# Four Strassen pairs in each mix of a two-layer hybrid decoder trunk, x kept in HBM meanwhile, feed-forward items in another order

## What was changed

In each mix the chunks rq0 and rk0, rg0 and rg1, gs0 and gs1, gr0 and gr1 are taken as pairs (rk, rg, gs, gr) of seven products each. The sums of the left operand for them are made at the start of the mix (`S_sum`, `S_hi`, `S_lo`) from a scaled copy of the transposed x. x itself is stored to HBM then, its place in SBUF serves as one more slot for raw weights, and x is loaded again (`x_in`) ahead of the output projection. The list of the mix is in another order, and so are the feed-forward items, whose order may now differ between the layers (both layers have the same lists); a pair may begin with product 1 or 5, and a sum on VectorE waits until the readers of the quarter that it overwrites are through. Units are split whole, 128x2048, in both kernels. The rest of the diff makes tables depend on the layer (`AT[l]`, `ITEMS[l]`, `DOWNS[l, f]`).

```diff
 SCHEDULE = """
-mk0.1+xt0 mk1.0+xt1 mk1.1 sq1.0 sq0.0 sq1.1 sq0.1 mv0.0 sqt skv.0 mv0.1 skt mv1.0 s0 mv1.1 mv_out e0 s1 rq0.0 mkt rq0.1 pt0 rk0.0 pv0 e1 rv0.0 s2 rk0.1 rot pt1 rv0.1 pv1 rv1.0 e2 s3 rv1.1 rqt rg0.0 pt2 e3 rg0.1 pv2 pt3 gs0.0 rkt rg1.0 rs rg1.1 pv3 gs1.0 st gs0.1 ro gs1.1 us0.0 us1.0 re us1.1 us0.1 rt mq1.0 mq0.0 mv_in mq1.1 mq0.1 gr0.0 mqt mkT_in gr0.1 gr1.0 ms ur0.0 gr1.1 me ur1.0 mn ur0.1 ur1.1 mpt gm0.0 gm0.1 gm1.0 mpv gm1.1 um1.0 um0.0 um0.1 mg0 um1.1 wo0.0 mg1 wo1.0 wo0.1 wo1.1+yt0
+mk0.1+xt0 mk1.0+xt1 mk1.1 skv.0 sq0.0 S_sum sq1.0 S_hi S_lo mkt sq1.1 sq0.1 skt mv0.0 sqt rk:5 mv0.1 s0 mv1.0 s1 e0 rk:1 rk:3 pt0 rk:6 mv1.1 mv_out rk:2 pv0 rk:7 e1 rv0.0 s2 rk:4 rg:5 rot pt1 rg:1 rqt pv1 rv0.1 e2 s3 rv1.0 e3 rg:3 pt2 rg:6 rv1.1 rkt rg:7 pv2 rg:2 rg:4 pt3 gs:5 rs gs:1 pv3 gs:3 gs:6 st gs:2 gs:7 us0.0 gs:4 ro us0.1 us1.0 mq1.0 us1.1 re mq1.1 mq0.0 mq0.1 gr:5 mqt gr:3 gr:1 rt mkT_in gr:6 gm0.0 gr:7 gr:2 gr:4 mv_in ms me ur0.0 mn x_in ur0.1 gm0.1 ur1.0 mpt gm1.0 ur1.1 mpv um0.0 um0.1 gm1.1 um1.0 mg0 um1.1 wo0.0 mg1 wo1.0 wo0.1 wo1.1+yt0
 """.split()
 
 PAIR_OF, STEPS = {}, []
...
-FFN_ORDER = {1: """
-u0.0 u0.1 u1.0 g0 u1.1 d0 g1 p0:5 p0:1 p0:3 p0:6 d1 p0:2 p0:7 p1:5 p0:4 g3 p1:3 p1:1 g2 d3 p1:6 p1:2 p1:7 p2:5 d2 p1:4 g5 p2:3 p2:1 g4 p2:6 d5 p2:2 p2:7 p3:5 d4 p2:4 g7 p3:1 p3:3 p3:6 g6 d7 p3:7 p3:2 p3:4 d6 g9 u10.0 g8 u10.1 d9 d8 g10 mix d10
-""".split(), 2: """
-u0.0 u0.1 u1.0 g0 u1.1 d0 p0:5 p0:1 g1 p0:3 u4.0 p0:6 u4.1 p0:2 p0:7 d1 p0:4 p1:5 g3 p1:1 p1:3 d3 g4 p1:6 g2 p1:2 d4 p1:7 p2:5 p1:4 d2 g6 p2:1 g5 p2:3 p2:6 p2:2 d6 p2:7 p3:5 d5 g8 p2:4 p3:3 p3:1 g7 p3:6 d8 p3:2 p3:7 d7 g10 p3:4 d10 g9 d9
+FFN_ORDER = {(0, 1): """
+u0.0 u0.1 u1.0 g0 u1.1 d0 g1 p0:5 p0:1 p0:3 p0:6 d1 p0:2 p0:7 p1:5 p0:4 g3 p1:3 p1:1 g2 d3 p1:6 p1:2 p1:7 p2:5 d2 g5 p1:4 p2:3 p2:1 g4 p2:6 p2:2 d5 p2:7 p3:5 p2:4 p3:3 g7 p3:1 d4 p3:6 d7 p3:7 g6 p3:2 p3:4 d6 u10.0 g9 u10.1 g8 d9 d8 g10 mix d10
+""".split(), (0, 2): """
+u0.0 u0.1 u1.0 g0 u1.1 d0 p0:5 p0:1 g1 p0:3 p0:6 u4.0 u4.1 p0:7 d1 p0:2 p0:4 p1:5 g4 p1:1 p1:3 g3 d4 p1:6 g2 p1:2 p1:7 p2:5 d3 p1:4 d2 g5 p2:1 g6 p2:3 p2:6 p2:2 d5 p2:7 p3:5 d6 p2:4 g8 p3:3 p3:1 g7 p3:6 p3:2 d8 p3:7 d7 g10 p3:4 d10 g9 d9
+""".split(), (1, 1): """
+u0.0 u0.1 u1.0 g0 u1.1 d0 g1 p0:5 p0:1 p0:3 p0:6 d1 p0:2 p0:7 p1:5 p0:4 g3 p1:3 p1:1 g2 d3 p1:6 p1:2 p1:7 p2:5 d2 g5 p1:4 p2:3 p2:1 g4 p2:6 p2:2 d5 p2:7 p3:5 p2:4 p3:3 g7 p3:1 d4 p3:6 d7 p3:7 g6 p3:2 p3:4 d6 u10.0 g9 u10.1 g8 d9 d8 g10 mix d10
+""".split(), (1, 2): """
+u0.0 u0.1 u1.0 g0 u1.1 d0 p0:5 p0:1 g1 p0:3 p0:6 u4.0 u4.1 p0:7 d1 p0:2 p0:4 p1:5 g4 p1:1 p1:3 g3 d4 p1:6 g2 p1:2 p1:7 p2:5 d3 p1:4 d2 g5 p2:1 g6 p2:3 p2:6 p2:2 d5 p2:7 p3:5 d6 p2:4 g8 p3:3 p3:1 g7 p3:6 p3:2 d8 p3:7 d7 g10 p3:4 d10 g9 d9
 """.split()}
+S_AFTER = {(0, 1): (1, 2, 3), (0, 2): (0, 1, 2), (1, 1): (0, 1, 2), (1, 2): (0, 1, 2)}
 
 
 WEIGHT = {1: "11", 5: "12", 3: "22", 6: "12", 7: "22", 4: "12", 2: "21"}
 SUMS = {5: "11", 6: "22", 7: "12", 4: "21"}
-NEEDS = {5: ("12", "11"), 3: ("22",), 2: ("21",)}
 SUM_EARLY = {7: 1}
-LAST_USE = {"11": 1, "12": 4, "21": 2, "22": 7}
-ADDED = {(1, 0): (7, 4), (1, 1): (6, 7, 4), (1, 2): (7, 4), (1, 3): (6, 7, 4), (2, 0): (7, 4), (2, 1): (6, 7, 4), (2, 2): (6, 7, 4), (2, 3): (6, 7, 4)}
+LAST_USE = {"11": (5, 1), "12": (4,), "21": (2,), "22": (7,)}
+ADDED = {(0, 'gr'): (7,), (0, 'gs'): (7, 4), (0, 'rg'): (7, 4), (0, 'rk'): (6, 7, 4), (1, 0): (7, 4), (1, 1): (6, 7, 4), (1, 2): (7, 4), (1, 3): (6, 7, 4), (2, 0): (6, 7, 4), (2, 1): (6, 7), (2, 2): (6, 7, 4), (2, 3): (6, 7, 4)}
+
+
+def needs(l, pair, m):
+
+    first = 1 if AT[l][(*pair, 1)] < AT[l][(*pair, 5)] else 5
+    if m == first:
+        return ("12", "11") if m == 5 else ("11",)
+    return {5: ("12",), 3: ("22",), 2: ("21",)}.get(m, ())
 
 
 def added(pair):
     return ADDED[pair[1:3]]
 
 
-def ffn_steps(f):
+def ffn_steps(l, f):
 
     def step(t):
...
+S_STEPS = {(l, f): [ITEMS[l][AT[l]["up", f, 0, 0] + n] for n in S_AFTER[l, f]] for l in range(DEPTH) for f in (1, 2)}
+AFTER_PAIRS = {(l, f): AT[l]["prod", f, len(PAIRS[f]) - 1, 4] for l in range(DEPTH) for f in (1, 2)}
...
-                until = there(LAST_USE[q])
+            for q in needs(l, item[:3], m):
+                until = max(there(p) for p in LAST_USE[q])
                 for p in SUMS:
                     if p not in added(item) and SUMS[p] == q:
                         until = max(until, sum_at[l, item[:3], p])
                 parts.append((quarter_unit(f, k, q), (l, item[:3], q), until))
-            if m in added(item):
-                users = [p for p in WEIGHT if WEIGHT[p] == WEIGHT[m] and AT["prod", f, k, p] < o % NI]
-                behind = [l * NI + AT["prod", f, k, p] for p in users]
+            if m in SUMS:
...
                         act.wait_ge(rstd_ready, l * 3 + 2)
+                    if kind == "sq" and PAIRS[0]:
+                        act.wait_ge(S_lo_split, 2 * sums_no(l, 0) + 2)
...
                                 act.wait_ge(msq_ready, l * 3 * TT + 2 * TT)
-                                act.dma_start(x_kept, raw_x[:, :]).then_inc(x_stored, 16)
+                                act.dma_start(x_kept, x[:, :, :].rearrange("p t d -> p (t d)")).then_inc(x_stored, 16)
...
-                        act.dma_start(raw_x[:, :], x_kept).then_inc(x_back, 16)
+                        act.dma_start(x[:, :, :].rearrange("p t d -> p (t d)"), x_kept).then_inc(x_back, 16)
...
                     dve.wait_ge(raw_loaded[to[0]], 16 * to[1])
                     dve.wait_ge(raw_loaded[plus[0]], 16 * plus[1])
+                    if sum_behind[o // NI, pair, m]:
+                        dve.wait_ge(weights_made, sum_behind[o // NI, pair, m])
                     nc.vector.tensor_tensor(raw_slot(to[0]), raw_slot(to[0]), raw_slot(plus[0]), ALU.add).then_inc(weights_made, 1)
```

## The computation

```python
for l in range(2):
    x = x + 0.5 * swiglu(rmsnorm(x, norm_ffn1[l]), ffn1_w1[l], ffn1_w3[l], ffn1_w2[l])
    h = rmsnorm(x, norm_mix[l])
    rq, rk, rv, rg, sq, sk, sv, mq, gl = jnp.split(h @ w_in[l], SPLIT_POINTS, axis=-1)
    ret = rmsnorm(retention(rq, rk, rv), ret_gn[l]) * silu(rg)
    swa = sliding_window_attention(sq, sk, sv, swa_sinks[l])
    mk, mv = jnp.split(rmsnorm(mem, norm_mem[l]) @ w_mem_kv[l], 2, axis=-1)
    mo = memory_attention(mq, mk, mv)
    gates = sigmoid(gl.reshape(B, S, 3, 1024))
    merged = (gates[:, :, 0] * (ret @ w_up_ret[l]) + gates[:, :, 1] * (swa @ w_up_swa[l])
              + gates[:, :, 2] * (mo @ w_up_mem[l]))
    x = x + merged @ w_o[l]
    x = x + 0.5 * swiglu(rmsnorm(x, norm_ffn2[l]), ffn2_w1[l], ffn2_w3[l], ffn2_w2[l])
return rmsnorm(x, norm_final)
```

## Baseline

| what | value |
|---|---|
| time, median of 3 runs | 1488.12 us (1487.14 to 1488.65) |
| the profiled execution's own time | 1486.64 us |
| its span, granted TensorE clock | 1484.7 us, 0.996 |
| TensorE matmuls busy | 1460.1 us (98%) |
| VectorE busy | 989.4 us (67%) |
| ScalarE busy | 873.4 us (59%) |
| DMA | 319.34 MB, mean 215 GB/s |
| chain that ended last | PE 92%, DVE 2%, DMA 2%, ACT 2% |
| quarter added by an accumulating DMA, issue to landing | 9.9 to 12.1 us (median, 1 MB) |

### Profiler output for the unedited kernel

One profiled execution on the slowest core, in us unless ns is written; L12 is line 12 of the kernel. 1 busy time (PEld: TensorE's weight loads), 2 busy tenths in 40 slices (PEclk: granted clock), 3 DMA queues, 4 the chain that ended last, 5 costly groups with the idle time before them and its releaser, 6 DMA issues.

```text
span 1484.7 us, 17181 instructions
## 1 busy us (share of the span) xinstructions
PE 1460.1 (98%) x6934; PEld 1210.0 (81%) x6934; DVE 989.4 (67%) x874; ACT 873.4 (59%) x1034; POOL 92.8 (6%) x109
## 2 busy tenths in 40 slices
PE   8999999999999999999999999999999999999997
PEld 5887888888888878888788878888888888788886
DVE  6998753663463658888789976545545455688885
ACT  6676655655444437576567665556645444476673
POOL 0000000220000000000000000003200000000000
PEclk9999999999999999999999999999999999999999
DMA  9899755644454546799939887455434644659991
GB/s 371 251 276 248 258 181 175 222 142 142 142 205 184 178 168 266 250 284 295 322 116 288 270 218 282 160 176 206 157 124 161 226 143 170 261 180 287 295 280 42
DMA packets 46493, 319.34 MB, mean 215 GB/s; under 512 B 5232, under 2 KB 5872, under 8 KB 8528
## 3 DMA queue, kind: packets, MB, share of 16 engines
q1 hardware_dynamic: 37392, 259.54, 47.0%
q0 software_dynamic: 6320, 44.96, 15.4%
q10 hardware_dynamic: 2704, 13.76, 2.5%
HBM read 312.99 MB, written 5.24 MB: 214 GB/s over the span
## 4 chain that ended last, share of the span: by engine, by line
PE 92%; DVE 2%; DMA 2%; ACT 2%; issue 1%; SPq 0%; POOLq 0%; POOL 0%; ACTq 0%
PE bank L741 28%; PE bank L743 28%; PE bank L742 27%; PE bank L797 4%; DVE w_lo L1532 1%; PE bank L972 1%; PE bank L1073 1%; PE bank L1055 1%; PE bank L946 1%; DMA raw_b<-in_stream 1%; ACT w_hi L1145 1%; PE bank L958 1%; DMA raw<-in_stream 1%; PE bank L970 0%; SPq L602 0%
## 5 line engine op out<-in xcount | busy, mean ns | idle before, releaser
L1532 DVE TENSOR_TENSOR w_lo<-raw,w_hi 128x2048 fp32r<-128x2048 f32 x179 | 414.0, 2313 | 382.7 <-ACT w_hi L1145 382.5
L1145 ACT ACTIVATE w_hi<-raw 128x2048 fp32r<-128x2048 f32 x179 | 342.4, 1913 | 269.8 <-PE bank L743 257.0
L741 PE MATMUL bank<-w_hi,hT_lo 128*128 128x512 f32 (+1 forms) x876 | 345.0, 394 | 4.2 <-DVE act_a L1596 3.4
L743 PE MATMUL bank<-w_lo,hT_hi 128*128 128x512 f32 (+1 forms) x876 | 338.3, 386 | 0.0
L742 PE MATMUL bank<-w_hi,hT_hi 128*128 128x512 f32 (+1 forms) x876 | 337.7, 385 | 0.0
L741 PEld LDWEIGHTS bank<-w_hi,hT_lo 128*128 128x128 f32 x876 | 164.7, 188 | 41.2 <-issue 5.1
L743 PEld LDWEIGHTS bank<-w_lo,hT_hi 128*128 128x128 f32 x876 | 164.5, 188 | 33.9
L742 PEld LDWEIGHTS bank<-w_hi,hT_hi 128*128 128x128 f32 x876 | 164.8, 188 | 30.9
L741 PE MATMUL bank<-w_hi,bT_lo 128*128 128x512 f32 x320 | 126.1, 394 | 0.0
L743 PE MATMUL bank<-w_lo,bT_hi 128*128 128x512 f32 x320 | 124.7, 390 | 0.0
L742 PE MATMUL bank<-w_hi,bT_hi 128*128 128x512 f32 x320 | 124.6, 389 | 0.0
(11 more groups left out here) (203 smaller groups left out, 2158.8 us busy)
## 6 DMA issues: line engine op xcount, KB each, us to landing
raw<-in_stream SPq DMA_DIRECT2D x177, 1024.0 KB, 4.9
raw_q<-in_stream SPq DMA_DIRECT2D x34, 1024.0 KB, 9.8
raw_b<-in_stream SPq DMA_DIRECT2D x33, 1024.0 KB, 9.3
raw<-in_stream POOLq DMA_DIRECT2D x21, 1024.0 KB, 9.9
raw_b<-in_stream POOLq DMA_DIRECT2D x11, 1024.0 KB, 11.6
raw_q<-in_stream POOLq DMA_DIRECT2D x10, 1024.0 KB, 12.1
raw<-in_stream SPq DMA_DIRECT2D x8, 256.0 KB, 7.3
memT<-in_memt ACTq DMA_DIRECT2D x2, 1024.0 KB, 4.9
```

The costliest lines, as they stand in the source:

```text
L741: nc.tensor.matmul(dst, xl, wh[:, a:b], start=first, stop=False, skip_group_check=more)
L743: return nc.tensor.matmul(dst, xh, wl[:, a:b], start=False, stop=last, skip_group_check=more)
L1145: nc.scalar.activation(slots(o)[0], raw_slot(s), ACT.Copy).then_inc(hi_split, 1)
L1532: nc.vector.tensor_tensor(lo, raw_slot(s), hi.bitcast(F32), ALU.subtract).then_inc(weights_made, 1)
```

## Expected

The prediction took TensorE to bound the kernel, busy 98% of the span. Its sum was 1488.1 - 21.8 (fewer matmuls) + 5 (waits) = 1471.3 us; it predicted 1471 us, range 1464 to 1481.

## Measured

New time over old: 0.9963, so close to no change.

| | before | changed kernel |
|---|---|---|
| time, median of 5 runs | 1487.14 us (1485.78 to 1488.65) | 1481.23 us (1479.45 to 1485.17) |
| ratio, 95% interval | | 0.9963 (0.9946 to 0.9980) |
| span of the profiled execution | 1484.7 us | 1478.6 us |
| its own time | 1486.64 us | 1480.42 us |

The account below looks back on a forecast made before the run.

Parts of the forecast that it names:

- The saving in matmuls: TensorE in the mix: four pairs in each of two layers remove 96 matmuls 0.227 us apart, 21.8 us less.
- VectorE's new work: Mix: splits, quarter sums, combinations out of PSUM and left-operand work add about 28 + 18 + 8 + 5 = 59 us a layer.
- The term for what comes back: Mix: most of the new VectorE and ScalarE work hides; TensorE waits add about 5 us in all.
- 2 to 3 us of waits a layer: Mix, runs rg to gs and in gr: TensorE waits expected there, about 5 us in all.
- An average share: VectorE's busy share over a mix of some 350 us was to go from about 52% to 69%.
- the run from rg to gs: Mix: back-to-back products of 2.7 us each, a split slot's turnaround nearly filling two; waits expected here and in gr.
- the way to a slower kernel: Eight pairs: a late quarter or VectorE's sums hold TensorE 3.5 us each, 28 us in all, giving 1494 us; slower 0.05.
- late quarters: Each pair: an accumulating load of a quarter, about 11 us, might come late; one alternative in the 28 us slower case.
- too few split slots: Mix: only three split slots; turnaround of 1.9 + 2.3 us plus evacuation of 0.7 us nearly fills two products.
- The feed-forward order: Feed-forward: the other order of its items was put at nothing.

## Afterwards

### Why the prediction was right in direction and wrong in size

The prediction said 1471 us, with a range of 1464 to 1481. The time was 1481.2 us, against 1487.1 us before: 6 us faster instead of 17.

**The saving in matmuls was right.** Four pairs a layer take away 96 matmuls at a pitch of 0.227 us, 21.8 us. The trace after has 6838 matmuls instead of 6934, at the same pitch while the clock is full. With GpSimd's rotation left out the two mixes were 8.3 and 9.0 us shorter than in the kernel before, of the 10.9 each that were promised. The size of VectorE's new work was right too: 59 us a layer were forecast, and VectorE was busy 60 us a layer longer (1109.8 against 989.4 us, two layers).

**The term for what comes back was mis-sized, and this is the miss.** The prediction put the waits of TensorE at 5 us. In the mix some 18 us came back: 10.8 of 10.9 us in the first, 7.6 of 10.9 in the second; and 1.6 us more in each, as a wait of that length near the end of each mix went with the new list. The main cause is that VectorE runs full in one stretch of each mix, about 293 to 331 us in the first, because the pairs rk and rg put splits and quarter sums onto it just where GpSimd rotates rq and rk, and the two engines hold each other up. The number that shows it: with the rotation cut to a few columns the changed kernel took 1468.3 us instead of 1481.2, 13 us less, and the same cut in the kernel before changed nothing (1486.7 against 1487.1 us). Without the rotation the forecast's 2 to 3 us of waits a layer come near: 2.7 and 2.2 us of named waits were left in the two mixes.

**How the 4 us wait comes about.** All engines work one list in order. TensorE's scores for the last of four head groups (s3 in the list) need four PSUM banks, and one of them holds the values of the second group (pv1) until VectorE has evacuated it. On VectorE that evacuation stands behind three splits and a quarter sum, most of them stretched: the splits up to 3.37 us from 2.29, the sum to 2.82. TensorE sat 4.2 us from the end of its matmuls to the scores. From 1 us before the end of that wait its granted clock was at half, 1.2 of 2.4 GHz, for 6.8 us: the sixteen score matmuls took 2.86 us instead of 1.51, and the weight matmuls behind them stood mostly 0.43 us apart instead of 0.227, which cost 1.2 us over six of them. This one place cost 4.2 + 1.35 + 1.2 = 6.8 us, by the same timeline. The second mix has a wait of 4.3 us and then the half clock for 3.4 us; the first has a second stretch of 3.4 us at half clock, from 371.6 us, which begins 2.3 us after a wait of 1.0 us for VectorE's decayed scores. The first mix thus had 10.2 us at half clock and the second 3.4; the 6.8 us more cost some 3 us by estimate, and the first mix lost 3.2 us more than the second.

**An average share said the wrong thing.** The prediction added VectorE's new work over the whole mix and got 69% from 52%; measured from 300 to 500 us it is 74%. That is no cause for a wait. But in the 41 us from 290 us it was 39.4 us busy (24.9 in the kernel before). The prediction looked for trouble where products stand back to back, in the run from rg to gs; the wait came ahead of that run, between rg's second product and its third. It left GpSimd out altogether. The trace of before had the sign: of VectorE's splits, 288 took 2.29 us, and the four that overlapped the rotation took 3.26 us in the mean. One of them, with GpSimd beside it:

```profile
310.53 3.24 DVE L1532 TENSOR_TENSOR w_lo<-raw,w_hi 128x2048 fp32r<-128x2048 f32 x1
310.30 1.32 POOL L679 TENSOR_TENSOR rot_a<-stB,rot 128x512 f32<-128x512 f32 x1
```

**Of the way to a slower kernel that the prediction named, half was at work.** It had late quarters, or VectorE's sums of quarters, hold TensorE 3.5 us in each of the eight pairs, 28 us in all. The sums did hold TensorE, but through a full VectorE in one place of each mix and not in each pair. Late quarters or too few split slots are not the main cause: VectorE had no idle time from 293.4 to 331 us in which it could have waited for either (its last wait for a load ended at 293.4 us, after 1.1 us). With nothing of the slots or the loads changed, taking away about 5.1 us of VectorE's sums a layer in this stretch took 8.6 us off the time (1472.6 us); taking away the like sums 50 us later took 1.8 us off (1479.5 us).

**The feed-forward order was put at nothing, and its worth stays open.** With the old feed-forward lists and the new mix the kernel took 1485.8 us. So the mix alone brought 1.2 us, and the old lists made the kernel 4.6 us slower. Not all of that is time of the feed-forward: its longest stage took 367.7 us with the old lists and between 366.0 and 370.0 us in five traces with the new ones. The ten executions with the old lists had a mean granted clock of 0.991, the five of the changed kernel 0.993, and that difference is some 3 us by estimate. Waits of 1.7 us for VectorE's activation products, 3.4 us in all, fell to 0.7. Why the half clock came more often with the old lists was not traced.

**Two of the four pairs cost more than they save.** With rk and rg as plain chunks and gs and gr as pairs the kernel took 1476.1 us, 5 us less than with all four.

What the Trainium skill says in "SBUF — State Buffer", section "SBUF: two separate sides", bears on this: GpSimd instructions that read SBUF and those VectorE instructions that have two SBUF inputs take turns on a shared port pair; whichever starts first holds it for its whole instruction while the other is blocked. The trace agrees: the two-input sum over 128x8 took 1.27 us beside the rotation and 0.16 us alone, while the masked scores, one of whose two inputs comes from PSUM, took 407 to 692 ns each with the rotation in the kernel and 411 to 684 ns with it left out. A split that started just ahead of a GpSimd instruction, at 311.48 us, kept its 2.28 us, and the GpSimd multiplication beside it took 2.85 us instead of 0.72.

That the half clock follows the pause agrees with "TensorE: Matmul & The Clock Gate" of the Trainium skill, section "Part 1: The HAM clock gate (the "warmup" mystery)", by which a TensorE that has been idle is clocked at 1.2 GHz; here the pitch went from 0.227 to 0.43 us behind a 4.2 us wait.

How the 13 us divide can only be estimated from the two traces: the two waits of 4.2 and 4.3 us went, and with them 13.6 us at half clock in the mixes, which cost some 6 us, as TensorE stood still for 1 us of them; against that the other named waits of TensorE grew from 14.2 to 16.7 us. What stays open: what it was worth that with the rotation left out GpSimd issued its next accumulating load 8.5 us earlier. With VectorE's sums for the pair rg left out that load went only 1.2 us earlier and the time still fell by 8.6 us, so it is not the main part. Moving the rotation or s3 to another place in the list was not tried.

### What to carry to other kernels

When work is moved from the bound engine to one with slack, look for the slack in the stretch where the work will land (here some 40 us), engine by engine, and not in the average of the stage; and count every engine that shares something with it. A GpSimd instruction that costs nothing while VectorE is half idle may cost its whole length once VectorE is full. In a kernel where all engines follow one list, a late evacuation holds TensorE through a PSUM bank, and here the half clock behind a pause of 4.2 us added 2.6 us more.

### What the runs showed of the hardware that was not expected

- Beside GpSimd's rotation a VectorE sum over 128x8 took 1.23 to 1.28 us instead of 0.16, and eight splits of 128x2048 took 2.55 to 3.38 us instead of 2.29. Six more splits overlapped the rotation and took no longer; each had started before the GpSimd instruction that it ran beside. GpSimd's add of 128x512 took up to 3.23 us instead of 1.27. VectorE lost about 6.7 us a layer to it (1109.8 us busy with the rotation, 1096.3 us without, two layers); in the kernel before it lost 3.2 (989.4 and 983.1 us).
- The reciprocal over 128x8, with one input, took 0.20 us beside the rotation as without it.
- Around the end of a wait of 4.2 us TensorE's granted clock was at half for 6.8 us, and for 3.4 us behind one of 4.3 us in the other mix: the same wait need not cost the same. The means of ten and of five executions of two kernels that differ in their feed-forward lists alone were 0.991 and 0.993.
